# A streaming encoder step on eight cores: more places for the first weight tiles of the output projection, and one place of the ring for the last input quarters

## The chip, the cores and the metric

The kernel runs on the eight cores of one Trainium2 chip as one program. The metric is device time in microseconds (us), that of the slowest core. Each core has its own instruction streams: PE (TensorE, matmuls), ACT (ScalarE), DVE (VectorE), POOL (GpSimd) and SP (SyncE, which here does nothing but issue DMAs, one after the other, each behind its wait).

## The reference

One layer of an encoder for a prompt of 512 rows and 32 sample rows, all of width 2048. Cut to what matters here:

```python
xn = rms_norm(x, p['norm1_w'])
aq, ak, av, mq, mk, mv, mo, mi, mf = split_in(xn @ p['w_in'])     # input projection, 2048 x 7184
...                                                              # 8 attention heads, 8 mLSTM heads
x = x + jnp.concatenate([att, ml], axis=-1) @ p['w_out']          # output projection, 2048 x 2048
hn = rms_norm(x, p['norm2_w'])
x = x + jnp.square(jax.nn.relu(hn @ p['w_up'])) @ p['w_down']     # MLP, 2048 x 8192 and 8192 x 2048
```

The sample rows attend over a cache of 1024 keys and values besides. Everything is float32.

## The kernel before

Each core takes one attention head and one mLSTM head after the other for its own 64 prompt rows and (on four cores) 8 sample rows. Keys and values need all rows, so the input projection is done for all of them on every core. The matmuls run in a rounded type (float32r), and to keep the accuracy each weight is split in two: ACT copies it to a high part (`w_hi`, or the high half of `b_four`, `b_first`, `b_five`), DVE subtracts that from the weight and writes the low part, and PE multiplies high by high, high by low and low by high (`three_passes`). A weight therefore goes from DRAM to a raw place, from there through ACT and DVE to a converted buffer, and from there to PE. The raw place is free once DVE has written the low part.

**The input projection** streams 228 quarters of 128 x 512 (256 KB). SP loads them into `raw_a`, 4 tiles of 4 quarters (`load_quarter`, L504 to L509); ACT and DVE convert each into one of four quarters of `w_hi` and `w_lo` (L1047, L1398), PE runs 12 matmuls on it (L671). The table `QUARTER_SLOT` says which place of `raw_a` each quarter takes: all 16 in turn, but the last 20 only 8, so that two tiles of `raw_a` come free early. `BETWEEN_QUARTERS` names the quarters behind which SP puts one whole tile of what follows.

**What follows** is a list of 152 tiles of 128 x 2048 (1024 KB), `MIX` and then the MLP: 4 tiles of sample keys, 4 of sample values (PE uses these raw), 16 row tiles, that is rows of the output projection's weight, and 128 tiles of the MLP's weights. SP loads them in this order with `load` (L511 to L546). `slots()` deals them their places, a queue of places in which a place goes to the end when it is used; `LATER` names places that join at a given tile. Each first use waits for what stood in that memory before: `raw_x` lies over `x_parts` and waits for PE's last use of it, `raw_g` waits for the last head's output (`h_ready`), `raw_n` for the attention rows (`att_mixed`), `raw_r` for the second norm (`rstd2_ready`), since `x_res` lay there. Every later use waits until the tile before it is converted or, for keys and values, used.

Row tiles and MLP tiles are converted by halves (128 x 1024): `split_rows` on ACT (L1306) and on DVE (L1784). Six buffers for halves are used in turn (`b_half`, `B_HALVES`): `b_five`, `b_first`, two in `w_hi` and `w_lo`, `b_four`, the second of `b_first`. A half may be converted once PE has used the half six before it (`b_used`), and both engines run three tiles ahead of PE (`AHEAD`). PE uses a half with 6 matmuls at L908.

PE's order around the change: attention of the last head and over the cache (L862, L891) is put by hand between the row tiles 0 to 6; then row tiles 7 to 15. DVE adds `x_res` (loaded by POOL) to the result (L1832), PE transposes it, ACT and DVE split it to `mix_hi` and `mix_lo`, and the MLP starts: four tiles of `up`, then by turns `down` and `up` of 16 blocks. After the last tile of an up block DVE takes relu (L1849), ACT squares it (L1356), PE transposes the hidden rows (L1012), ACT and DVE split them (`hidden_high`, `hidden_low`). In the order of ACT and DVE these steps stand behind the conversion of the tile three further on.

Of the kernel before, what the change touches and what calls it, by code (L numbers as in the profile page):

```python
# [134 lines left out]
N_SLOT, R_SLOT = Z_SLOT + 1, Z_SLOT + 3  # L135
RING_B = R_SLOT + 1
# [5 lines left out]
QUARTER_SLOT = [s % RING_Q if s < LATE else (s - LATE) % 8 for s in range(A_QUARTERS)]  # L142
assert LATE % RING_Q == 0
BETWEEN_QUARTERS = {LATE + 2: 0, LATE + 5: 1, LATE + 8: 2, LATE + 10: 3}
B_HALVES = 6
AHEAD = B_HALVES // 2

LATER = {18: G_SLOT, 29: N_SLOT, 30: N_SLOT + 1, 41: R_SLOT}


def slots():

    order = [Z_SLOT, M_SLOT, 2, 3, 1, X_SLOT, X_SLOT + 1, 0] + [X_SLOT + i for i in range(2, RING_X)]
    ring = deque([M_SLOT, 2, 3, X_SLOT + 1, 1, 0, X_SLOT] + [X_SLOT + i for i in range(2, RING_X)])
    while len(order) < B_TILES:
        slot = LATER[len(order)] if len(order) in LATER else ring.popleft()
        order.append(slot)
        ring.append(slot)
    return order
# [3 lines left out]
FIRST_OF_ALL = len((Z_SLOT, M_SLOT)) + RING_A + RING_X  # L163
# [70 lines left out]
def build(nc, x_all, x_own, x_out, wgate, wproj, wcore, wmlp, smalls, masks, picks, c0_in, y_out, k_out, v_out, st_out, m_out, conv_out):  # L234
# [3 lines left out]
    with ctx:  # L238
# [42 lines left out]
        raw_a = sb("raw_a", [P, RING_A, TILE])  # L281
        w_hi, w_lo = sb("w_hi", [P, 4, QUARTER], f32r), sb("w_lo", [P, 4, QUARTER], f32r)
# [13 lines left out]
        with (nc.sbuf_tensor("x_res", [W, D_MODEL], f32) as x_res, nc.sbuf_tensor("x2", [W, D_MODEL], f32) as x2,  # L296
# [38 lines left out]
        with nc.sbuf_tensor("raw_n", [P, 2, TILE], f32) as raw_n:  # L335
            pass
# [38 lines left out]
        def b_half(part, half):  # L375

            i = half % B_HALVES
            if i in (2, 3):
                return (w_hi, w_lo)[part][:].rearrange("p a b -> p (a b)")[:, (i - 2) * HALF:(i - 1) * HALF]
            if i in (1, 5):  # L380
                return b_first[:, part, i // 5, :]
            return b_four[:, part, :] if i == 4 else (b_five_hi, b_five_lo)[part][:]
# [46 lines left out]
        def raw(b):  # L429
# [65 lines left out]
        last_loaded = [sem(f"last_loaded{i}") for i in range(4)]  # L495
# [5 lines left out]
        def _(sp):  # L501
# [9 lines left out]
            def load(b):  # L511
# [57 lines left out]
        def _(pool):  # L569
# [67 lines left out]
            pool.wait_ge(sT_done, 1)  # L637
# [4 lines left out]
        def _(pe):  # L642
# [285 lines left out]
            def project(i, sides=(0, 1)):  # L928
# [101 lines left out]
        def _(act):  # L1030
# [261 lines left out]
            def split_rows(i, sides=(0, 1)):  # L1292
# [3 lines left out]
                for half in (2 * i + side for side in sides):  # L1296
                    if half == 1:

                        act.wait_ge(quarter_done, A_QUARTERS)
                    elif half == 4:  # L1300

                        act.wait_ge(direct_done, 1)
                    if half >= B_HALVES:

                        act.wait_ge(b_used, half - B_HALVES + 1)
# [737 lines left out]
```

## Time and profile before

| what | us |
|---|---|
| runs of the kernel before: median, lowest | 978.89, 978.49 |
| the profiled execution, its own time | 980.11 |
| its span, slowest core (5) | 978.3 |
| spans of all cores | 972.3 to 978.3 |
| PE, DVE, ACT busy | 950.5, 700.3, 576.7 |

The span runs from the first to the last instruction of the slowest core; 1.8 us of the execution's own time lie outside it. Matmuls are pipelined and their ends are modelled, so a busy PE in the table is one that always had a matmul under way, not one at its peak. Idle time of an engine counts only where the chain of waits goes through it. The granted TensorE clock is 1.00 throughout, its upper level.

### The profile page before, as it was taken

What the parts mean: (1) busy time and instruction counts of PE and PEld (TensorE: products, weight loads), DVE (VectorE), ACT (ScalarE), POOL (GpSimd) and SP (SyncE); (2) the same over time, 40 slices, a digit from 0 to 9 for tenths busy, and PEclk for the clock granted to TensorE, in tenths of its full rate; (3) what the DMA queues carried; (4) which work ended last, traced back from release to release, by engine and by line L of the source; (5) the groups of instructions that cost most, each with busy time, mean ns of one, the idle gap of its engine ahead of it and who ended that gap; (6) DMA issues with size and microseconds to landing.
All of it is one profiled execution on the core that took longest, in us unless ns stands there. A gap on an engine that the chain in (4) does not pass through costs nothing.

```text
span 978.3 us, 12217 instructions; the slowest of 8 cores (972.3 to 978.3 us)
## 1 busy us (share of the span) xinstructions
PE 950.5 (97%) x4577; PEld 726.8 (74%) x4577; DVE 700.3 (72%) x1070; ACT 576.7 (59%) x875; POOL 21.6 (2%) x54
## 2 busy tenths in 40 slices
PE   6999999999999999999999999999999999999997
PEld 6987788777778888888888666677676676666664
DVE  6987764676585555555466468898888887878776
ACT  7756645445545343434354468777777776666664
POOL 1010200000000000000000000000000000000000
PEclk9999999999999999999999999999999999999999
DMA  9887752756555232615288999999999999999993
GB/s 273 250 236 216 182 153 75 163 143 159 152 164 147 86 89 83 159 40 147 82 269 267 306 313 339 343 340 327 344 345 332 340 337 341 338 339 339 341 342 136
DMA packets 58523, 229.22 MB, mean 234 GB/s; under 512 B 6992, under 2 KB 7632, under 8 KB 39040
## 3 DMA queue, kind: packets, MB, share of 16 engines
q1 hardware_dynamic: 56928, 224.55, 72.0%
q0 software_dynamic: 1248, 3.67, 3.0%
q8 instruction: 36, 0.59, 0.2%
q10 hardware_dynamic: 288, 0.22, 0.1%
q14 instruction: 23, 0.19, 0.1%
HBM read 227.05 MB, written 1.37 MB: 233 GB/s over the span
## 4 chain that ended last, share of the span: by engine, by line
PE 73%; DMA 18%; DVE 5%; ACT 3%; issue 1%; POOL 0%; SPq 0%; ACTq 0%
PE psum L671 31%; PE psum L908 20%; PE psum L689 6%; DMA raw_g<-in_mlp 4%; DMA raw_m<-in_mlp 4%; DMA raw_r<-in_mlp 4%; DMA raw_n<-in_mlp 3%; DMA raw_x<-in_mlp 3%; PE psum L674 3%; PE psum L653 3%; PE psum L891 1%; PE psum L862 1%; DVE b_five_lo L1784 1%; ACT b_five_hi L1306 1%; PE psum L780 1%
## 5 line engine op out<-in xcount | busy, mean ns | idle before, releaser
L671 PE MATMUL psum<-x_parts,w_hi 128*128 128x512 f32 x896 | 280.0, 394 | 0.2 <-DVE k_T L1538 0.2
L1047 ACT ACTIVATE w_hi<-raw_a 128x512 fp32r<-128x512 f32 (+1 forms) x228 | 140.4, 623 | 204.4 <-PE psum L671 166.8
L1398 DVE TENSOR_TENSOR w_lo<-raw_a,w_hi 128x512 fp32r<-128x512 f32 (+1 forms) x228 | 153.8, 684 | 139.1 <-ACT w_hi L1047 138.7
L671 PEld LDWEIGHTS psum<-x_parts,w_hi 128*128 128x128 f32 x896 | 165.8, 188 | 33.3 <-DVE k_T L1538 0.4
L671 PE MATMUL psum<-x_parts,w_lo 128*128 128x512 f32 x448 | 175.0, 391 | 0.0
L671 PEld LDWEIGHTS psum<-x_parts,w_lo 128*128 128x128 f32 x448 | 84.1, 188 | 18.2
L1784 DVE TENSOR_TENSOR w_lo<-raw_x,w_hi 128x1024 fp32r<-128x1024 f32 x56 | 66.6, 1221 | 16.5 <-ACT w_hi L1306 15.6
L908 PE MATMUL psum<-b_first,mix_hi 128*96 128x512 f32 x212 | 66.3, 394 | 0.0
L1306 ACT ACTIVATE w_hi<-raw_x 128x1024 fp32r<-128x1024 f32 x56 | 57.3, 1053 | 12.7 <-PE psum L908 6.5
L908 PE MATMUL psum<-b_first,hid_hi 128*96 128x512 f32 x172 | 53.9, 394 | 1.0 <-DVE b_first L1867 1.0
L1784 DVE TENSOR_TENSOR b_four<-raw_a,b_four 128x1024 fp32r<-128x1024 f32 x27 | 33.0, 1222 | 16.9 <-ACT b_four L1306 16.6
L908 PEld LDWEIGHTS psum<-b_first,mix_hi 128*96 128x96 f32 x212 | 34.0, 161 | 14.8
L908 PE MATMUL psum<-w_hi,mix_hi 128*96 128x512 f32 x108 | 43.3, 401 | 0.4 <-DVE mix_lo L1836 0.4
L908 PE MATMUL psum<-w_hi,mix_lo 128*96 128x512 f32 x108 | 42.5, 394 | 0.0
L908 PE MATMUL psum<-w_lo,mix_hi 128*96 128x512 f32 x108 | 42.5, 394 | 0.0
L908 PE MATMUL psum<-b_first,mix_lo 128*96 128x512 f32 x106 | 41.7, 393 | 0.0
L689 PE MATMUL psum<-w_hi,mine_hi 128*96 128x512 f32 x96 | 38.4, 400 | 1.8 <-DVE w_lo L1398 1.5
L1784 DVE TENSOR_TENSOR b_first<-raw_a,b_first 128x1024 fp32r<-128x1024 f32 x31 | 37.8, 1219 | 0.6
L1306 ACT ACTIVATE b_four<-raw_a 128x1024 fp32r<-128x1024 f32 x27 | 28.5, 1055 | 16.2 <-DMA raw_a<-in_mlp 8.7
L689 PE MATMUL psum<-w_hi,mine_lo 128*96 128x512 f32 x96 | 37.9, 395 | 0.0
L908 PEld LDWEIGHTS psum<-b_first,hid_hi 128*96 128x96 f32 x172 | 27.6, 161 | 13.7 <-DVE b_first L1867 1.9
L689 PE MATMUL psum<-w_lo,mine_hi 128*96 128x512 f32 x96 | 37.7, 392 | 0.0
(363 smaller groups left out, 1860.5 us busy)
## 6 DMA issues: line engine op xcount, KB each, us to landing
raw_a<-in_proj SPq DMA_DIRECT2D x224, 256.0 KB, 5.0
raw_x<-in_mlp SPq DMA_DIRECT2D x49, 1024.0 KB, 32.5
raw_a<-in_mlp SPq DMA_DIRECT2D x35, 1024.0 KB, 32.8
raw_n<-in_mlp SPq DMA_DIRECT2D x18, 1024.0 KB, 32.6
raw_x<-in_core SPq DMA_DIRECT2D x12, 1024.0 KB, 10.2
raw_m<-in_mlp SPq DMA_DIRECT2D x9, 1024.0 KB, 32.7
raw_a<-in_core SPq DMA_DIRECT2D x8, 1024.0 KB, 7.4
raw_g<-in_mlp SPq DMA_DIRECT2D x8, 1024.0 KB, 31.8
```

What stands on the lines that cost most here:

```text
L653: last = nc.tensor.matmul(out[:, half, :], w[:, s % 4, i * m:(i + 1) * m], x[:, k, half * HB:(half + 1) * HB], start=k == 0 and n_ == 0, s ...
L671: last = nc.tensor.matmul(one_bank(u), stationary, x[:, k, 0:SEQ], start=start, stop=stop)
L674: last = nc.tensor.matmul(out[:, half, :], stationary, x[:, k, half * HB:(half + 1) * HB], start=start, stop=stop)
L689: last = nc.tensor.matmul(psum[0:W, 4, :], x[:, k, :], w[:, s % 4, :], start=k == 0 and n_ == 0, stop=k == KT - 1 and n_ == 2)
L780: nc.tensor.matmul(psum[:, 5, 0:W], mv_tok[:, c, 0:DK], dec[:, c, :], start=c == 0, stop=False)
L862: last = nc.tensor.matmul(psum[:, 4, 0:SAMPLE_KEYS], q_all[:, h, :], tile[:, h * SAMPLE_KEYS:(h + 1) * SAMPLE_KEYS], start=h == 0, stop=h ...
L891: last = nc.tensor.matmul(out, sT[:, c, :], tile[:, c * 2 * DK:(c + 1) * 2 * DK], start=c == 0, stop=False)
L908: last = nc.tensor.matmul(out, x, b_half(part, half)[:, cols], start=start and n_ == 0, stop=stop and n_ == 2)
L1047: nc.scalar.activation(w_hi[:, s % 4, 0:n_], raw_quarter(s)[:, 0:n_], ACT.Copy).then_inc(hi_ready, 1)
L1306: nc.scalar.activation(b_half(0, half), raw(b)[:, half % 2 * HALF:(half % 2 + 1) * HALF], ACT.Copy).then_inc(b_hi_ready, 1)
L1398: nc.vector.tensor_tensor(w_lo[:, s % 4, 0:n_], raw_quarter(s)[:, 0:n_], w_hi[:, s % 4, 0:n_].bitcast(f32), ALU.subtract).then_inc(lo_read ...
L1784: nc.vector.tensor_tensor(b_half(1, half), raw(b)[:, half % 2 * HALF:(half % 2 + 1) * HALF], b_half(0, half).bitcast(f32), ALU.subtract).t ...
```

## The change

1. **Two tiles in `w_hi` and `w_lo`.** `raw_w` lies over them. Values 2 and 3 are loaded there when PE has done the last quarter (`quarter_done`), used raw, and the place is not used again for raw tiles. Until then the halves have four buffers instead of six (`HALF_IN`, a table in place of the remainder by six): from half 16, row tile 8, on there are six again, and halves 16 and 17 wait for PE's use of values 3.
2. **More places.** `raw_t` (used once, later overwritten by `x2`) and `raw_r` join with `raw_g` once the last head's output is there. `x_res` has moved over the first place of `raw_n`; so POOL loads it when the attention rows are mixed (`att_mixed`) and not after `sT_done`, and that place of `raw_n` joins only with `rstd2_ready`.
3. **The last 20 quarters** take turns in 4 places, one tile of `raw_a`, and a fifth whole tile goes out between them.
4. **Order on ACT and DVE.** The attention rows are split to high and low in two pieces, the first for two heads; row tile 8's halves stand on either side of `attended`; DVE's additions of `x_res` stand ahead of row tile 17's (the MLP's second) conversion; in the MLP relu, square and the hidden split stand ahead of the conversion of the tile three further on.
5. The last tile's four pieces count on `x_loaded` in place of semaphores of their own.

```diff
-QUARTER_SLOT = [s % RING_Q if s < LATE else (s - LATE) % 8 for s in range(A_QUARTERS)]
+QUARTER_SLOT = [s % RING_Q if s < LATE else (s - LATE) % 4 for s in range(A_QUARTERS)]
-BETWEEN_QUARTERS = {LATE + 2: 0, LATE + 5: 1, LATE + 8: 2, LATE + 10: 3}
-B_HALVES = 6
-AHEAD = B_HALVES // 2
-LATER = {18: G_SLOT, 29: N_SLOT, 30: N_SLOT + 1, 41: R_SLOT}
+BETWEEN_QUARTERS = {LATE + 2: 0, LATE + 5: 1, LATE + 8: 2, LATE + 10: 3, LATE + 12: 4}
+AHEAD = 3
+FIVE, FIRST, HIGH_W, LOW_W, FOUR, SECOND = range(6)
+SIX_FROM = 16
+def half_buffers():
+    order, ring = [], deque([FIVE, FIRST, FOUR, SECOND])
+    for half in range(2 * B_SPLIT):
+        if half == SIX_FROM:
+            ring.extendleft((LOW_W, HIGH_W))
+        order.append(ring.popleft())
+        ring.append(order[-1])
+    return order
+HALF_IN = half_buffers()
+def half_in_place_of(half):
+    return max((e for e in range(half) if HALF_IN[e] == HALF_IN[half]), default=None)
+LATER = {19: G_SLOT, 20: T_SLOT, 21: R_SLOT, 31: N_SLOT + 1, 43: N_SLOT}
...
+        with nc.sbuf_tensor("raw_w", [P, 2, TILE], f32) as raw_w:
+            pass
         w_hi, w_lo = sb("w_hi", [P, 4, QUARTER], f32r), sb("w_lo", [P, 4, QUARTER], f32r)
...
+                elif b < FIRST_OF_ALL and slot >= W_SLOT:
+                    sp.wait_ge(quarter_done, A_QUARTERS)
...
-                    if slot == G_SLOT:
+                    if slot in (G_SLOT, T_SLOT, R_SLOT):
                         sp.wait_ge(h_ready, HEADS)
-                    elif slot == R_SLOT:
+                    elif slot == N_SLOT:
                         sp.wait_ge(rstd2_ready, 1)
...
-            pool.wait_ge(sT_done, 1)
+            pool.wait_ge(att_mixed, 1)
             pool.dma_start(x_res[:], x_out).then_inc(res_loaded, 16)
...
+                    if half_in_place_of(half) is not None:
+                        act.wait_ge(b_used, half_in_place_of(half) + 1)
...
+                    elif HALF_IN[half] in (HIGH_W, LOW_W):
+                        act.wait_ge(direct_done, DIRECT.index((VALUES, 3)) + 1)
...
                 nc.vector.tensor_tensor(x2[:, s], out_bank(g), x_res[:, s], ALU.add).then_inc(x2_ready, 1)
+            split_rows(KT + AHEAD - 2)
...
             for i in range(KT, B_SPLIT):
-                if i + AHEAD < B_SPLIT - 1:
-                    split_rows(i + AHEAD)
                 for f in range(BLOCKS):
                     if i == KT + up_tile(f) + 3:
                         relu_norm(f)
                     if i == HIGH_AT[f]:
                         hidden_low(f)
+                if i + AHEAD < B_SPLIT - 1:
+                    split_rows(i + AHEAD)
```

The last two pieces are DVE's; ACT's loop is changed in the same way. What moves on the engines is seen in their orders (line, operation, what it writes and reads, shape, count). First SP, around the last quarters (`raw_a<-in_proj`), before:

```order
L509 DMA raw_a<-in_proj 128x512 x2
L546 DMA raw_a<-in_core 128x2048
L509 DMA raw_a<-in_proj 128x512 x9
L546 DMA raw_a<-in_core 128x2048
L546 DMA raw_x<-in_core 128x2048 x2
```

and in the change:

```order
L541 DMA raw_a<-in_proj 128x512 x2
L580 DMA raw_a<-in_core 128x2048
L541 DMA raw_a<-in_proj 128x512 x2
L580 DMA raw_a<-in_core 128x2048
L541 DMA raw_a<-in_proj 128x512 x7
L580 DMA raw_x<-in_core 128x2048 x2
```

The tile that stood behind all quarters (keys 2) now stands ahead of the last seven. Next SP behind the first tiles in `raw_x`, before:

```order
L546 DMA raw_x<-in_core 128x2048 x4
L546 DMA raw_m<-in_core 128x2048
L546 DMA raw_a<-in_core 128x2048 x2
L546 DMA raw_x<-in_core 128x2048
L546 DMA raw_a<-in_core 128x2048 x2
L546 DMA raw_g<-in_core 128x2048
L546 DMA raw_x<-in_core 128x2048 x5
L546 DMA raw_m<-in_mlp 128x2048
```

and in the change:

```order
L580 DMA raw_x<-in_core 128x2048 x4
L580 DMA raw_w<-in_core 128x2048 x2
L580 DMA raw_m<-in_core 128x2048
L580 DMA raw_a<-in_core 128x2048 x2
L580 DMA raw_x<-in_core 128x2048
L580 DMA raw_a<-in_core 128x2048
L580 DMA raw_g<-in_core 128x2048
L580 DMA raw_t<-in_core 128x2048
L580 DMA raw_r<-in_core 128x2048
L580 DMA raw_x<-in_core 128x2048
L580 DMA raw_a<-in_core 128x2048
L580 DMA raw_x<-in_mlp 128x2048 x4
```

The two places `raw_w` stand ahead of the second use of `raw_m`, and `raw_t` and `raw_r` beside `raw_g`, so the four places of `raw_x` that came last hold MLP tiles already. Last DVE at the last up block, before (`b_five_lo<-raw_r` is the conversion of the tile three further on):

```order
L1784 TENSOR_TENSOR b_four<-raw_a,b_four 128x1024
L1784 TENSOR_TENSOR b_first<-raw_a,b_first 128x1024
L1784 TENSOR_TENSOR b_five_lo<-raw_r,b_five_hi 128x1024
L1784 TENSOR_TENSOR b_first<-raw_r,b_first 128x1024
L1849 TENSOR_SCALAR relu<-psum,rstd 96x512
L1784 TENSOR_TENSOR w_lo<-raw_x,w_hi 128x1024 x2
```

and in the change, where that conversion is `b_five_lo<-raw_x`:

```order
L1822 TENSOR_TENSOR b_four<-raw_x,b_four 128x1024
L1822 TENSOR_TENSOR b_first<-raw_x,b_first 128x1024
L1822 TENSOR_TENSOR w_lo<-raw_x,w_hi 128x1024 x2
L1889 TENSOR_SCALAR relu<-psum,rstd 96x512
L1822 TENSOR_TENSOR b_five_lo<-raw_x,b_five_hi 128x1024
L1822 TENSOR_TENSOR b_first<-raw_x,b_first 128x1024
```

The relu stands one tile's conversion earlier.

## Rows read from the trace of the kernel before

**Rows 1.** The page, part 2: busy share of the DMA engines, 40 slices.

```profile
DMA  9887752756555232615288999999999999999993
```

**Rows 2.** Chain that ended last, in order of time: start us, us, what.

```profile
765.46 35.62 DMA raw_m<-in_mlp
...
956.67 14.83 PE psum L908 x63
```

**Rows 3.** Two stretches: us, busy us by engine (x instructions), PEclk, DMA share, GB/s.

```profile
615.00:825.00 210.00, 210.00 (x932) 146.54 (x931) 184.60 (x168) 160.59 (x169) 0.00 (x0) 1.00 1.00 338
825.00:975.00 150.00, 138.02 (x598) 92.92 (x596) 117.52 (x111) 97.19 (x106) 0.00 (x0) 1.00 0.91 312
```

**Rows 4.** The same columns: first core 2, then core 5 twice.

```profile
497.00:575.00 78.00, 77.94 (x385) 56.92 (x385) 42.75 (x70) 40.16 (x67) 0.53 (x1) 1.00 0.92 297
...
497.00:575.00 78.00, 77.94 (x385) 57.05 (x384) 42.11 (x71) 39.76 (x67) 0.53 (x1) 1.00 0.93 294
825.00:950.00 125.00, 115.49 (x503) 78.36 (x502) 98.98 (x91) 84.14 (x90) 0.00 (x0) 1.00 1.00 340
```

**Rows 5.** SP's DMA issues in order of time: start us, us, what, count.

```profile
490.42 0.80 SPq L546 DMA_DIRECT2D raw_x<-in_core  x2
...
511.09 0.33 SPq L546 DMA_DIRECT2D raw_m<-in_core  x1
519.75 2.72 SPq L546 DMA_DIRECT2D raw_a<-in_core  x2
...
526.86 7.98 SPq L546 DMA_DIRECT2D raw_a<-in_core  x2
...
557.39 0.33 SPq L546 DMA_DIRECT2D raw_m<-in_mlp  x1
564.50 0.80 SPq L546 DMA_DIRECT2D raw_a<-in_mlp  x2
```

**Rows 6.** Stretches of 5 us, columns as in rows 3.

```profile
480.00:485.00 5.00, 5.00 (x24) 4.14 (x23) 2.73 (x8) 1.97 (x4) 0.00 (x0) 1.00 0.00 0
520.00:525.00 5.00, 5.00 (x28) 4.11 (x27) 4.69 (x9) 0.92 (x2) 0.00 (x0) 1.00 0.62 192
535.00:540.00 5.00, 5.00 (x30) 3.90 (x29) 2.45 (x8) 3.61 (x6) 0.00 (x0) 1.00 0.75 224
565.00:570.00 5.00, 5.00 (x29) 3.52 (x29) 0.28 (x1) 1.69 (x6) 0.00 (x0) 1.00 0.79 257
```

**Rows 7.** Chain in 500 to 580 us, columns as in rows 2.

```profile
504.52 2.77 PE psum L671 x12
...
542.31 3.60 PE psum L891 x16
...
560.87 3.60 PE psum L891 x16
...
571.84 8.36 PE psum L908 x35
```

**Rows 8.** VectorE in order of time: start us, us, what [idle before].

```profile
530.43 0.26 DVE L1653 TENSOR_TENSOR ah<-psum,dabs 128x96 f32<-128x96 f32 x1
...
562.00 1.23 DVE L1784 TENSOR_TENSOR b_first<-raw_a,b_first 128x1024 fp32r<-128x1024 f32 x1
```

**Rows 9.** The page, part 6: issues, KB each, median us to landing.

```profile
raw_a<-in_proj SPq DMA_DIRECT2D x224, 256.0 KB, 5.0
...
x_res<-in_res POOLq DMA_DIRECT2D x1, 768.0 KB, 11.7
```

**Rows 10.** VectorE after the projection, columns as in rows 8.

```profile
593.79 2.47 DVE L1832 TENSOR_TENSOR x<-psum,x_res 96x512 f32<-96x512 f32 x4
```

**Rows 11.** All engines near the end, columns as in rows 8.

```profile
951.29 1.06 ACT L1306 ACTIVATE b_five_hi<-raw_r 128x1024 fp32r<-128x1024 f32 x1 [1.14 <-DMA raw_r<-in_mlp]
...
955.44 0.63 ACT L1356 ACTIVATE hid<-relu 96x512 f32<-96x512 f32 x1 [2.14 <-DVE relu L1849]
...
956.12 0.55 PE L1012 MATMUL psum<-ident,hid 96*128 96x96 f32 x4 [1.51 <-ACT hid L1356]
```

More of the change, by code:

```diff
@@ L141 @@
 LATE = A_QUARTERS - 20
-QUARTER_SLOT = [s % RING_Q if s < LATE else (s - LATE) % 8 for s in range(A_QUARTERS)]
+QUARTER_SLOT = [s % RING_Q if s < LATE else (s - LATE) % 4 for s in range(A_QUARTERS)]
 assert LATE % RING_Q == 0
-BETWEEN_QUARTERS = {LATE + 2: 0, LATE + 5: 1, LATE + 8: 2, LATE + 10: 3}
-B_HALVES = 6
-AHEAD = B_HALVES // 2
-LATER = {18: G_SLOT, 29: N_SLOT, 30: N_SLOT + 1, 41: R_SLOT}
+BETWEEN_QUARTERS = {LATE + 2: 0, LATE + 5: 1, LATE + 8: 2, LATE + 10: 3, LATE + 12: 4}
[14 more added lines that the diff above has]
+LATER = {19: G_SLOT, 20: T_SLOT, 21: R_SLOT, 31: N_SLOT + 1, 43: N_SLOT}
 def slots():
-    order = [Z_SLOT, M_SLOT, 2, 3, 1, X_SLOT, X_SLOT + 1, 0] + [X_SLOT + i for i in range(2, RING_X)]
-    ring = deque([M_SLOT, 2, 3, X_SLOT + 1, 1, 0, X_SLOT] + [X_SLOT + i for i in range(2, RING_X)])
+    order = [Z_SLOT, M_SLOT, 2, 3, 1, X_SLOT, X_SLOT + 1, 0] + [X_SLOT + i for i in range(2, RING_X)] + [W_SLOT, W_SLOT + 1]
+    ring = deque([M_SLOT, 2, 3, X_SLOT + 1, 1, X_SLOT, 0] + [X_SLOT + i for i in range(2, RING_X)])
     while len(order) < B_TILES:
@@ L295, in build @@
             pass
-        with (nc.sbuf_tensor("x_res", [W, D_MODEL], f32) as x_res, nc.sbuf_tensor("x2", [W, D_MODEL], f32) as x2,
+        with nc.sbuf_tensor("above_r", [P, TILE], f32), nc.sbuf_tensor("raw_t", [P, TILE], f32) as raw_t:
+            pass
+        with (nc.sbuf_tensor("over_r", [P, TILE], f32), nc.sbuf_tensor("x2", [W, D_MODEL], f32) as x2,
               nc.sbuf_tensor("past_mix_lo", [P, PAST_MIX_LO], f32), nc.sbuf_tensor("relu", [W, BLOCK], f32) as relu, nc.sbuf_tensor("hid", [W, 2, BLOCK], f32) as hid,
@@ L336, in build @@
             pass
+        with nc.sbuf_tensor("x_res", [W, D_MODEL], f32) as x_res:
+            pass
         with nc.sbuf_tensor("att_rows", [HEADS * QS, HEADS * DK], f32) as att_rows:
@@ L375, in b_half @@
         def b_half(part, half):
[L377 to L382, printed above, removed]
+            i = HALF_IN[half]
+            if i in (HIGH_W, LOW_W):
+                return (w_hi, w_lo)[part][:].rearrange("p a b -> p (a b)")[:, (i - HIGH_W) * HALF:(i - HIGH_W + 1) * HALF]
+            if i in (FIRST, SECOND):
+                return b_first[:, part, i // SECOND, :]
+            return b_four[:, part, :] if i == FOUR else (b_five_hi, b_five_lo)[part][:]
         def up_tile(f):
@@ L434, in raw @@
                 return {M_SLOT: raw_m[:, 0, :], G_SLOT: raw_g[:], Z_SLOT: raw_z[:], R_SLOT: raw_r[:]}[s]
+            if s == T_SLOT:
+                return raw_t[:]
+            if s >= W_SLOT:
+                return raw_w[:, s - W_SLOT, :]
             if s >= N_SLOT:
@@ L938, in project @@
                     pe.wait_ge(mix_lo_ready, 3)
+                elif i == HEADS + 2:
+                    pe.wait_ge(mix_lo_ready, 4)
                 for side in sides:
@@ L1337, in _ @@
             act.wait_ge(att_mixed, 1)
-            nc.scalar.activation(mix_hi[:, 0:HEADS, :], mix[:, 0:HEADS, :], ACT.Copy).then_inc(mix_hi_ready, 1)
-            for i in range(9, KT + AHEAD - 1):
+            nc.scalar.activation(mix_hi[:, 0:2, :], mix[:, 0:2, :], ACT.Copy).then_inc(mix_hi_ready, 1)
+            nc.scalar.activation(mix_hi[:, 2:HEADS, :], mix[:, 2:HEADS, :], ACT.Copy).then_inc(mix_hi_ready, 1)
+            for i in range(9, KT + AHEAD - 2):
                 split_rows(i)
+            split_rows(KT + AHEAD - 2)
             for g in range(4):
@@ L1372, in _ @@
                         hidden_high(f)
+                if i + AHEAD < B_SPLIT - 1:
+                    split_rows(i + AHEAD)
             for g in range(4):
                 half = 2 * (B_SPLIT - 1) + g // 2
-                act.wait_ge(last_loaded[g], 16)
+                act.wait_ge(x_loaded[g], 32)
                 if g % 2 == 0:
-                    act.wait_ge(b_used, half - B_HALVES + 1)
+                    act.wait_ge(b_used, half_in_place_of(half) + 1)
                 nc.scalar.activation(b_half(0, half)[:, g % 2 * QUARTER:(g % 2 + 1) * QUARTER],
@@ L1818, in _ @@
                                            op0=ALU.mult, op1=ALU.mult).then_inc(att_mixed, 1)
-            split_mix(3, slice(0, HEADS))
-            for i in range(9, KT + AHEAD - 1):
+            split_mix(3, slice(0, 2))
+            split_mix(4, slice(2, HEADS))
+            for i in range(9, KT + AHEAD - 2):
                 split_rows(i)
@@ L1863, in _ @@
                         hidden_low(f)
+                if i + AHEAD < B_SPLIT - 1:
+                    split_rows(i + AHEAD)
             def last_low(g):
```

26 lines of the change are left out of this document (12 added, 14 removed).

## Prediction

> **What bounds the kernel now.** I read the share of the DMA engines in 40 slices, then the chain that ended last, then busy time by stretch, then SP's issues in the one stretch that was left.
>
> The DMA digits show two halves: from 1 to 9 tenths, mostly 5, while the input projection runs, and 9 almost without a break in the second half [rows 1]. From 765 us on the chain's long pieces are single weight tiles on their way (35.62 us from issue to landing), and PE comes back only for the last 14.83 us [rows 2]. So PE carries the middle and the DMA the end. Between 615 and 825 us PE is busy 210.00 of 210 us; between 825 and 975 it is busy 138.02 of 150, so 12.0 us are idle, while the DMA still moves at full rate [rows 3]. Late tiles could come up to 12.0 us sooner before PE is the bound again.
>
> When the last tile comes is settled much earlier. A 1.049 MB tile at the 340 GB/s of 825 to 950 us takes 3.08 us; between 497 and 575 us the rate is only 294 [rows 4], from 615 on it is 338 [rows 3]. What is lost there is never made up, as the queue is full ever after. The reason stands in SP's issues: every load waits for its place, and places come free late. Tiles go out at 490.42, then one at 511.09 and the next at 519.75; one at 526.86 and the next some 7.7 us later; one at 557.39 and the next at 564.50 [rows 5]. Behind each gap the DMA share drops: 0.62 at 520 to 525, 0.75 at 535 to 540, 0.79 at 565 to 570 [rows 6].
>
> **The change part by part.** The profiled execution took 980.11 us, its span is 978.3 (1.8 lies around it), and the median of the runs is 978.89, 1.2 below it. The sum is made on 980.11.
>
> *How large the holes are, three ways.* By bytes: (340 - 294) / 340 x 78 us = 10.6 us [rows 4]. By tiles: from the issue at 490.42 to the one at 564.50, both into a dry queue, 20 tiles go out; 20 x 3.08 is 61.6 us, x_res (0.79 MB at 340 GB/s) 2.3, together 63.9 of 74.1, so 10.2 us [rows 5]. By share: the stretch is 93% busy, so 0.07 x 78 = 5.5 us [rows 4]. The share counts slow packets as busy, and x_res, 96 rows on another queue, still has to be moved. I take 9 us, close to the tile count; 5.5 and 10.6 are the ends.
>
> *Does the new order fill them?* Call a weight tile of the output projection a row tile. Two tiles (values 2 and 3) are now loaded into w_hi and w_lo as soon as PE is done with the input projection: its last twelve matmuls end at 507.29 (504.52 + 2.77 [rows 7]), when two or three older tiles are still in flight. The reused raw_m comes behind them. That is two tiles, 6.2 us of transfer, before the wait that ends at 519.75, so the first hole closes. Three more, raw_g, raw_t and raw_r, wait only for the last head's output, written at 530.43 to 530.69 [rows 8]: 9.2 us of transfer ahead of the wait for values 0 (PE is done with it at 545.91 [rows 7]), and the second and third hole close. To check the later places I count on: with a queue that never runs dry, the n-th tile from the issue at 490.42 on lands near 496 + 3.1 n (2.3 more after x_res), and the next has to be issued some 3 us before. Held against the times at which the trace before frees the places, most come 2 to 8 us ahead of need. Tightest is row tile 8's place, the 26th tile: wanted by 570.5, free at 570.1 by the sum on half buffers below. Two more, behind the conversions at 602 to 607 us, have less than 1 us in hand, so a miss there costs tenths. I count the 9 us as gained.
>
> *The last 20 quarters in one place.* What it buys is one tile (keys 2) issued some quarters earlier, where it was the last one before the issue at 490.42. But at 480 to 485 us the DMA share is 0.00 [rows 6], and the next tiles wait for PE to leave x_parts, not for the DMA. So it gains 0. What could it cost? A quarter place is used again after four quarters of 2.77 us matmuls, 11.1 us [rows 7]; a quarter lands 5.0 us after its issue [rows 9], 8.1 behind a whole tile. That fits by 3 us, and PE has four converted quarters in w_hi and w_lo besides. Cost 0; if that cover went, about 1 us for each of the five tiles put between.
>
> *Four half buffers for the first 16 halves.* A half may be converted only after PE has used the one four before it. Row tile 7 now waits for row tile 5, as row tile 8 did before; that conversion ended at 563.23 [rows 8], and PE comes to row tile 7 one tile (2.8 us) before row tile 8, which starts at 571.84 [rows 7]. Row tile 8 waits for values 3, done at 564.47 [rows 7]: with ACT's copies ahead of it, its halves take 1.06 on ACT and 1.23 on DVE [rows 8, 11], done near 568.0 and 570.1, against 571.8 and 573.2. Cost 0 by 3 us of cover.
>
> *x_res later.* On POOL's queue it landed 11.7 us after its issue [rows 9]. It now goes out when the attention rows are mixed, some 2 us before 571.84 [rows 7], and lands at about 582; behind four tiles then queued (4 x 3.08, and 2.3 of its own) at 585. DVE's additions began at 593.79 [rows 10] and may now begin 1 to 2 us sooner. Behind it on POOL stands only the wait for the small outputs. Cost 0.
>
> *DVE's additions ahead of row 17's conversion.* Two halves, 2.4 us of DVE, move from ahead of the additions (593.79, 2.47 us long [rows 10]) to behind them, ahead of mix_lo, for which PE's first MLP tile waits. The additions cannot all use the room, as the last one waits for PE's last projection matmul. So that tile comes 0 to 2.4 us late; I take 1.2. On a path with 12 us in hand: 0.
>
> *relu and the hidden split ahead of conversions.* In steady state PE does not wait there. At the end it does: at 956.12 PE had waited 1.51 us for the last hid, because ACT's square stood behind a conversion whose tile landed at 951.2, and ACT itself waited 2.14 us for DVE's relu [rows 11]. In the new order relu and square run before that conversion. I take 1.5 us; the ends are 0 and 2.1.
>
> Sum: 980.11 - 9 - 1.5 = 969.6; on the median's scale 968.4, said as **968.5**. That uses 10.5 of the 12.0 us that PE leaves.
>
> **The rivals.**
> *New holes, half the gain.* SP issues in order, and the tiles around 593 to 607 us wait for conversions that DVE now makes 1.2 us later; if the queue runs dry there, or the true size of the holes is what the share says, 5.5 us are left and the end gains nothing: 973.4, say 974. For it: the two places with less than 1 us in hand. Against: a conversion that is 1.2 us late makes a hole of about that size, not of 4 us.
>
> *No gain, because the memory behind the DMA is the limit.* Then a hole on one core is bandwidth that another core uses, and filling all holes makes every tile slower. But the eight cores dip in the same stretch, core 2 to 297 GB/s and core 5 to 294 [rows 4], so no core uses another's holes. Time if it held: 978.5.
> The Trainium skill (HBM Reference, Specifications (TRN2)) says that the two cores of a domain share its bandwidth, so that a core streaming alone runs well above its share; by that rule alone filled holes would be worth less than their width, at worst 0 and 978.5. The equal dips speak against the worst case here.
>
> *PE becomes the bound.* If all holes fill and the end is smooth, the gain stops at PE's 12.0 us: 966.9, or 965.5 if PE's own waits between 575 and 625 us shrink too.
>
> *Slower: PE starves on four half buffers.* If the conversions of row tiles 2 to 8 came on PE's path, each tile would cost one half's 1.06 + 1.23 = 2.3 us, 16 us together. From 12 us of PE delay on, it decides; 4 us over gives 983. For it: row tile 7's conversion runs straight after row tile 5's use. Against: up to row tile 8 PE is full of attention matmuls between row tiles, and the cover is 3 to 5 us each time.
>
> *The change does not do what it says* holds for the single place alone: worth 0 in my sum already.
>
> **How the numbers follow.** Forecast 0.63; half the gain 0.16; no gain 0.07; PE bound 0.08; slower 0.06. The likeliest case's own range is 966 to 972. The range given goes from 964.5 (the PE bound, and 1 us for what differs between executions) to 976 (the half gain and 2 us): what lies outside is no gain, slower, and little else. Two per cent, about what a measurement of this kernel can tell from no change, is 19.6 us: faster by that would need more than PE's 12.0 us, 0.02; slower by that needs 32 us of PE delay, 0.02; within, 0.96.
>
> **What would show it.** Right: DMA at 330 GB/s or more in each 5 us from 500 to 610, where now 192 and 224 stand; PE's first idle time in the MLP some 30 tiles later than 825 us; the last tile landed about 9 us earlier; the wait at L1012 gone at the end. The single place: quarters convert as before, PE's input projection ends at 507 within 0.5 us. Wrong: dips that only moved (after 570 or 600), a rate below 330 with a full queue (then memory is the bound), PE waiting on a conversion between 520 and 575, or x_res later than 593.

## The result and the profile after

The change took 970.11 us (median of four runs, 969.49 to 970.33). Beside the kernel before on the same chip its ratio is 0.9911, 95% interval [0.9887, 0.9935]: 8.7 us of 978.5, between 6.4 and 11.1. Ratios here leave out executions in which cores of one die ran at a lower clock, so they, and not the medians, are compared. The profiled execution took 970.26 us against 980.11. Forecast were 968.5, with 964.5 to 976.0 as the range: the time lies in it, 1.6 us later than said. It also lies within two per cent, on which 0.96 stood; but two per cent was called "about what a measurement of this kernel can tell from no change", and here the interval tells 0.9% from nothing.

First the page, part 2: the DMA digits that answer [rows 1].

```profile
DMA  8887762656555333206469999999999999999994
```

The slices up to the 16th are much as before. The 22nd slice (508 to 533 us) is a 9 already, where 8 stood, and 9 holds from there on. Then stretches (us, busy us by engine, PEclk, DMA share, GB/s) that answer [rows 3, 4]: core 5 twice, and core 2.

```profile
497.00:575.00 78.00, 78.00 (x387) 57.52 (x386) 42.02 (x77) 38.27 (x68) 1.07 (x2) 1.00 0.97 331
825.00:950.00 125.00, 125.00 (x557) 87.44 (x556) 108.11 (x101) 92.73 (x101) 0.00 (x0) 1.00 1.00 340
...
497.00:575.00 78.00, 78.00 (x387) 57.43 (x386) 42.07 (x71) 38.83 (x67) 1.08 (x2) 1.00 0.97 332
```

294 GB/s have become 331. At 340 GB/s that is (331 - 294) / 340 x 78 = 8.5 us of transfer gained, against the 9 of the forecast. All eight cores went from 293 to 297 GB/s to 330 to 333 in this stretch. Later the rate is what it was (338 and now 341 in 615 to 825). And PE, 115.49 of 125 us busy in 825 to 950 before, is busy all 125.00.

SP's issues (start us, us, what, count), answering [rows 5]:

```profile
491.94 0.80 SPq L580 DMA_DIRECT2D raw_x<-in_core  x2
...
508.85 0.81 SPq L580 DMA_DIRECT2D raw_w<-in_core  x2
...
532.24 0.33 SPq L580 DMA_DIRECT2D raw_g<-in_core  x1
532.62 0.66 SPq L580 DMA_DIRECT2D raw_t<-in_core  x1
533.32 0.46 SPq L580 DMA_DIRECT2D raw_r<-in_core  x1
...
564.80 7.11 SPq L580 DMA_DIRECT2D raw_a<-in_mlp  x2
```

The first pair goes out 1.5 us later than before (490.42); the reason follows at e1. The two tiles in raw_w go out at 508.85, and raw_g, raw_t and raw_r together at 532 to 533. The last row is a pair of which the second waited 6.8 us for row tile 8's place. What these issues do to the rate, in stretches of 5 us (answering [rows 6]; the last two are for the clock):

```profile
520.00:525.00 5.00, 5.00 (x28) 4.01 (x27) 4.86 (x10) 2.05 (x4) 0.00 (x0) 1.00 1.00 336
535.00:540.00 5.00, 5.00 (x27) 3.80 (x27) 3.94 (x10) 3.08 (x6) 0.00 (x0) 1.00 1.01 339
565.00:570.00 5.00, 5.00 (x27) 2.98 (x26) 1.23 (x1) 2.68 (x5) 0.00 (x0) 1.00 1.00 347
570.00:575.00 5.00, 5.00 (x25) 3.60 (x24) 3.82 (x6) 4.09 (x8) 0.53 (x1) 1.00 0.63 238
595.00:600.00 5.00, 2.38 (x20) 1.92 (x19) 5.00 (x11) 4.08 (x17) 0.00 (x0) 0.88 1.00 339
600.00:605.00 5.00, 5.00 (x13) 3.32 (x12) 4.41 (x12) 4.94 (x8) 0.00 (x0) 0.50 1.00 342
```

The three dips (192, 224 and 257 GB/s) are filled. One is new, 238 at 570 to 575: (340 - 238) / 340 x 5 = 1.5 us. It stands where the forecast called its check tightest, at row tile 8. The sign asked for, 330 GB/s or more in each 5 us from 500 to 610, is not met everywhere: 500 to 520 stand at 316 to 324 and 575 to 585 at 308 and 293, with the DMA engines 96% busy or more.

Now the chain from 566 us on (start us, us, what):

```profile
570.51 22.96 PE psum L942 x99
...
593.57 1.32 DVE x L1871 x2
...
596.27 2.27 DVE w_lo L1822 x2
598.54 0.91 DVE mix_lo L1876 x4
...
599.50 19.70 PE psum L942 x72
...
947.06 14.56 PE psum L942 x63
```

From 765 us on this chain held long DMA pieces before [rows 2]; now it holds none behind 566 us. PE, and for 5.9 us DVE between the projection and the MLP, carry it. In it stands row 17's conversion, `w_lo`, 2.27 us, which the change moved from ahead of the additions to between them and `mix_lo`. PE there, in the kernel before and in the change (idle time in brackets):

```profile
594.52 2.34 PE L984 MATMUL psum<-ident,x 96*128 96x96 f32 x16 [0.22 <-DVE x L1832]
597.22 0.47 PE L908 MATMUL psum<-w_hi,mix_hi 128*96 128x512 f32 x1 [0.36 <-DVE mix_lo L1836]
...
595.38 1.49 PE L1020 MATMUL psum<-ident,x 96*128 96x96 f32 x16
599.50 1.17 PE L942 MATMUL psum<-b_four,mix_hi 128*96 128x512 f32 x2 [2.62 <-DVE mix_lo L1876]
```

PE waits 2.62 us for mix_lo, 0.36 before, and its first MLP matmul comes 2.3 us later (599.50 against 597.22). Of these, 0.9 us are older: the transposes of x already begin at 595.38 and not at 594.52. Then the granted clock stands at its lower level, 0.50 (1.2 GHz), from 600 to 605 us, and the first six MLP tiles take 19.70 us. Does any of that reach the end, or does the DMA set it? Twelve runs follow. All ratios are to the kernel before on the same chip; 0.0010 is 1 us.

### The profile page after: what moved, and what is told of

The parts are those of the page before. It is cut to its first block, busy times and chain, and to the rows that moved or that the text cites. A ratio compares the mean times of both kernels' runs of the same rounds, so it can differ in the third digit from the quotient of the medians.

```text
span 968.4 us, 12222 instructions; the slowest of 8 cores (963.3 to 968.4 us)
## 1 busy us (share of the span) xinstructions
PE 949.1 (98%) x4577; PEld 729.6 (75%) x4577; DVE 697.5 (72%) x1071; ACT 573.9 (59%) x876; POOL 21.6 (2%) x54
## 4 chain that ended last, share of the span: by engine, by line
PE 93%; DVE 3%; ACT 1%; DMA 1%; issue 0%; POOL 0%; SPq 0%; ACTq 0%; DVEq 0%
PE psum L942 41%; PE psum L705 29%; PE psum L723 6%; PE psum L708 3%; PE psum L687 3%; PE psum L925 1%; PE psum L896 1%; DMA raw_a<-in_proj 1%; DVE w_lo L1436 1%; PE psum L814 1%; PE psum L794 1%; PE psum L796 1%; PE psum L812 1%; PE psum L803 1%; ACT w_hi L1083 1%; PE psum L1048 1%
## 5 line engine op out<-in xcount | busy, mean ns | idle before, releaser
L942 PE MATMUL psum<-b_first,mix_hi 128*96 128x512 f32 x224 | 71.2, 399 | 0.0
L1822 DVE TENSOR_TENSOR b_first<-raw_x,b_first 128x1024 fp32r<-128x1024 f32 x47 | 57.3, 1219 | 0.1
L1341 ACT ACTIVATE b_first<-raw_x 128x1024 fp32r<-128x1024 f32 x47 | 49.5, 1053 | 2.6 <-PE psum L942 2.6
L942 PE MATMUL psum<-b_first,mix_lo 128*96 128x512 f32 x112 | 44.6, 398 | 0.0
L1822 DVE TENSOR_TENSOR w_lo<-raw_n,w_hi 128x1024 fp32r<-128x1024 f32 x32 | 37.7, 1220 | 4.1 <-ACT w_hi L1341 4.1
L942 PE MATMUL psum<-b_four,mix_hi 128*96 128x512 f32 x112 | 36.5, 408 | 2.6 <-DVE mix_lo L1876 2.6
L1822 DVE TENSOR_TENSOR b_five_lo<-raw_x,b_five_hi 128x1024 fp32r<-128x1024 f32 x28 | 34.2, 1220 | 6.4 <-ACT b_five_hi L1341 6.4
L942 PE MATMUL psum<-w_hi,mix_hi 128*96 128x512 f32 x96 | 38.3, 399 | 0.0
L942 PE MATMUL psum<-w_lo,mix_hi 128*96 128x512 f32 x96 | 38.0, 395 | 0.0
L942 PE MATMUL psum<-w_hi,mix_lo 128*96 128x512 f32 x96 | 37.8, 394 | 0.0
## 6 DMA issues: line engine op xcount, KB each, us to landing
raw_x<-in_core SPq DMA_DIRECT2D x8, 1024.0 KB, 11.1
```

What stands on the lines that cost most here:

```text
L942: last = nc.tensor.matmul(out, x, b_half(part, half)[:, cols], start=start and n_ == 0, stop=stop and n_ == 2)
L1341: nc.scalar.activation(b_half(0, half), raw(b)[:, half % 2 * HALF:(half % 2 + 1) * HALF], ACT.Copy).then_inc(b_hi_ready, 1)
L1822: nc.vector.tensor_tensor(b_half(1, half), raw(b)[:, half % 2 * HALF:(half % 2 + 1) * HALF], b_half(0, half).bitcast(f32), ALU.subtract).t ...
```

## The experiments

Three theories. **D**: the landing of the last tiles sets the end, and what it gained in the first holes is the gain; PE's delays cost nothing. **P**: PE's early delays set the end now. **K**: the tile that the single place sends out early is part of the gain.

**e1, eight places for the last 20 quarters again.**

```diff
-QUARTER_SLOT = [... (s - LATE) % 4 for s in range(A_QUARTERS)]
+QUARTER_SLOT = [... (s - LATE) % 8 for s in range(A_QUARTERS)]
-BETWEEN_QUARTERS = {..., LATE + 10: 3, LATE + 12: 4}
+BETWEEN_QUARTERS = {..., LATE + 10: 3}
```

> The change, but the last 20 quarters take turns in 8 places again and keys 2 goes out behind them, as before. Theory P (with the holes filled PE is the bound from the first row tile to the end, and the single place holds quarter 12 of the last 20 back: ACT wanted it at 470.96 us before, it landed at 468.06 behind a whole tile, and ACT took it at 472.86): 0.5 to 0.9 us faster than the change, about 969.4. Theory D (the last landing still sets the end, PE's small delays are absorbed): no difference, 970.1. Theory K (the fifth early tile is what fills part of the holes): 1 to 3 us slower than the change.

Ratio 0.9928 [0.9913, 0.9943]: 1.7 us slower than the change, with intervals that overlap, so the single place is worth between nothing and 2 us: P, which wanted e1 faster, finds no support in it, and K stays open. It has a price of its own. ACT in the change, and PE's busy time from 465 to 475 us in the change (in e1 it is 10.00):

```profile
472.86 0.63 ACT L1083 ACTIVATE w_hi<-raw_a 128x512 fp32r<-128x512 f32 x1 [3.96 <-DMA raw_a<-in_proj]
```

```profile
465.00:475.00 10.00, 9.61 (x47) 7.74 (x47) 3.54 (x8) 3.40 (x8) 0.00 (x0) 1.00 0.59 211
```

A quarter behind a whole tile comes late, ACT waits for the DMA, PE loses 0.39 us on this core. On others it is more: core 7 in e9, the change again, waits at the same place for `v_new`, which ACT writes behind that quarter:

```profile
475.16 1.10 PE L794 MATMUL psum<-k_T,q_blk 128*128 128x512 f32 x2 [1.90 <-ACT v_new L1205]
```

```profile
475.00:480.00 5.00, 4.84 (x17) 3.81 (x18) 0.91 (x3) 1.60 (x6) 0.00 (x0) 0.67 0.37 105
```

The clock falls there too, PE ends the input projection at 510.75 us (507.30 on core 5 before), and this core is the slowest of e9. The kernel before, e1 and e4 have eight places, and no core of theirs waits there. So the forecast's 3 us of cover did not hold. That neither e1 nor e4 is faster for it says that the end is held elsewhere as well.

On core 5 of the change the projection ends at 508.82, 1.5 us later than before. Only 0.4 of that is this wait: its first matmul starts at 9.28 us against 8.33, a difference as large as between the cores of one execution (8.20 to 9.32).

**e2, e3, e4: PE's delay at the MLP's start taken away.** e2 puts the four half conversions of the MLP's second and third tile between the four groups of `mix_lo`, e3 restores the order of before, e4 is e1 and e2 together.

```diff
 e2
-            split_rows(KT + AHEAD - 2)
             for k in range(KT):
...
+                if k % 4 == 3:
+                    split_rows(KT + AHEAD - 2 + k // 8, (k // 4 % 2,))
-            split_rows(KT + AHEAD - 1)
 e3
-            for i in range(9, KT + AHEAD - 2):
+            for i in range(9, KT + AHEAD - 1):
...
-            split_rows(KT + AHEAD - 2)
             for k in range(KT):
```

> The change, but behind the additions DVE writes mix_lo in four groups of four, with the four half conversions of MLP tiles 2 and 3 between the groups, so PE's first MLP tile no longer waits for a whole conversion. Theory P: PE's idle time of 2.62 us before its first MLP tile falls below 1 us, the granted clock does not fall to its lower level there, PE's tiles come about 3.8 us earlier, and the end comes 1.5 to 2 us earlier, where the last landing (956.2 us) becomes the bound: about 968.3. Theory D: PE's tiles come earlier in the middle, the end does not move: 970.1.

> The change, but DVE converts the second MLP tile ahead of the additions again, as before. Theory P: PE's idle time before its first MLP tile is 0.4 to 0.6 us as in the kernel before, the clock falls on fewer cores, 1.5 to 2 us faster than the change, about 968.4. Theory D: no difference, 970.1.

> e1 and e2 together. Theory P: the last landing becomes the bound, PE waits for tiles again near the end; 2 to 2.5 us faster than the change, about 967.8. Theory D: no difference, 970.1.

Ratios 0.9918 [0.9906, 0.9930], 0.9924 [0.9912, 0.9936] and 0.9918 [0.9905, 0.9931]. In the profiled executions the clock stayed at 1.00 around 600 us on every core, and PE's wait for mix_lo fell to 1.2, 0.4 and 1.2 us; the time did not move. P falls as the whole answer. What holds the end in e2 is in its chain (core 0):

```profile
903.87 35.08 DMA raw_x<-in_mlp
...
942.43 0.67 DVE relu L1888
...
943.66 1.05 ACT b_five_hi L1341
...
944.74 1.24 DVE b_five_lo L1822
...
946.02 14.80 PE psum L942 x63
```

A tile lands at 938.95, and from there to the end nothing is idle for long. The conversion behind it stands behind relu and square, and PE waits 1.3 us for it at 946.02: the wait for the last hid is gone, and the new order has put one for a conversion in its place.

**e5, without the two places over w_hi and w_lo** (and with six half buffers from the start).

```diff
-    order = [...] + [W_SLOT, W_SLOT + 1]
+    order = [...]
...
-    order, ring = [], deque([FIVE, FIRST, FOUR, SECOND])
+    order, ring = [], deque([FIVE, FIRST, HIGH_W, LOW_W, FOUR, SECOND])
...
-LATER = {19: G_SLOT, 20: T_SLOT, 21: R_SLOT, 31: N_SLOT + 1, 43: N_SLOT}
+LATER = {17: G_SLOT, 18: T_SLOT, 19: R_SLOT, 31: N_SLOT + 1, 43: N_SLOT}
```

> The change without the two places over w_hi and w_lo; six half buffers from the start, as before; raw_g, raw_t and raw_r take the 17th to 19th tile. Theory D (the last landing sets the end, and holes ahead of 575 us were what moved it): the first hole comes back. Before moved 287, 192 and 269 GB/s in the three stretches of 5 us from 515 to 530 where 340 can flow, that is (53 + 148 + 71) / 340 x 5 = 4.0 us; the 1.5 us that the change still loses at 570 to 575 may go, as row tile 8 need no longer wait for values 3. Last landing 2.5 to 4 us later than in the change, end 972.5 to 974. Rival R (the gain comes from the order on ACT and DVE in the MLP, not from places): as the change, 970.

Ratio 0.9956 [0.9942, 0.9969], 4.4 us slower than the change: 974.3 by the median, just above what D expected. SP's issues and the stretch where the first hole is back:

```profile
512.08 0.33 SPq L578 DMA_DIRECT2D raw_m<-in_core  x1
520.74 1.39 SPq L578 DMA_DIRECT2D raw_a<-in_core  x2
```

```profile
520.00:525.00 5.00, 5.00 (x28) 4.00 (x27) 4.86 (x10) 1.91 (x3) 0.00 (x0) 1.00 0.56 170
```

**e6, without raw_t, raw_r only from the 44th tile.**

```diff
-LATER = {19: G_SLOT, 20: T_SLOT, 21: R_SLOT, 31: N_SLOT + 1, 43: N_SLOT}
+LATER = {19: G_SLOT, 31: N_SLOT + 1, 43: N_SLOT, 44: R_SLOT}
```

> The change without raw_t, and with raw_r joining only at the 44th tile, as x_res did let it before. Theory D: two tiles fewer can be on their way from 532 us on until row tile 8's place comes free near 571, and the queue is dry there already in the change; so up to two tiles of 3.08 us, 6.2 us, are lost by 575, less what the queue had in hand: last landing 4 to 6 us later, end 974 to 976. Rival R (the order on ACT and DVE brought the gain): 970.

Ratio 0.9980 [0.9971, 0.9989], 6.7 us slower than the change: 976.4 by the median, just above what D expected. The holes:

```profile
545.00:550.00 5.00, 5.00 (x22) 2.75 (x21) 2.45 (x3) 0.90 (x1) 0.00 (x0) 1.00 0.57 211
570.00:575.00 5.00, 5.00 (x23) 3.54 (x22) 4.16 (x6) 4.34 (x8) 0.53 (x1) 1.00 0.49 120
```

Either group of places taken away gives back about half of the gain or more (4.4 and 6.7 of 8.7 us; that they sum to more than the whole would follow if a late tile is no longer covered by the other group, which no run shows). R, that the order on ACT and DVE brought the gain, falls: both runs keep that order.

**e7, relu, square and hidden split behind the conversions again.**

```diff
             for i in range(KT, B_SPLIT):
+                if i + AHEAD < B_SPLIT - 1:
+                    split_rows(i + AHEAD)
                 for f in range(BLOCKS):
...
-                if i + AHEAD < B_SPLIT - 1:
-                    split_rows(i + AHEAD)
```

> The change with one part undone: in the MLP the conversion of the tile three further on stands again ahead of relu, square and the hidden split, on ACT and DVE. My prediction's term: 1.5 us later (0 to 2.1), so 971.5, with PE's wait for the last hid back. Rival R: it carries the gain, 977 to 979. Rival 0: nothing, 970, because PE then waits for the last hid where in the change it waits for a conversion that stands behind relu, or because PE's last 18 us are without a gap either way.

Ratio 0.9926 [0.9910, 0.9942], 1.5 us slower than the change by the middle, with an interval that also holds nothing: not settled by the time. PE's waits from 825 us on (line, releaser, us in total, times, longest) show what the order does, in e7 and then in the change:

```profile
PE psum L942 <- DVE hid_lo L1893: 2.1, 2, 1.4
PE psum L1048 <- ACT hid L1394: 1.2, 1, 1.2
PE psum L942 <- DVE w_lo L1907: 1.0, 2, 0.7
```

```profile
PE psum L942 <- DVE w_lo L1907: 0.9, 2, 0.7
```

**e8 and e11, 2.1 MB less to move**, on e2 and on the change. Four MLP tiles are loaded only by half, so part of the MLP works on older data: these two kernels leave work out and serve only to show where PE's bound lies.

```diff
+                if b in (60, 70, 80, 90):
+
+                    sp.dma_start(raw(b)[:, 0:HALF], src[:, 0:HALF]).then_inc(raw_loaded[SLOT_OF[b]], 16)
+                    return
                 sp.dma_start(raw(b), src).then_inc(raw_loaded[SLOT_OF[b]], 16)
```

> e2 (mix_lo in four pieces, PE 4 us earlier than in the change) with four MLP tiles loaded only by half, so 2.1 MB less to move; the other half of each keeps older data, so this part of the MLP is computed on wrong weights. Theory D alone (the DMA sets the end and PE has room): 2.1 MB at 340 GB/s are 6.2 us, end 5 to 6 us earlier, 964 to 965. Theory B (the two bounds have met: PE's steady 2.83 us a tile from 822.5 us at its 96th MLP tile gives the same end as the landings, within 1 to 1.5 us): end 1 to 1.5 us earlier, 968.5 to 969, while the last landing comes several us earlier.

> The change with four MLP tiles loaded only by half, 2.1 MB less to move (that part of the MLP on older weights). e8 did this to the kernel whose PE is 4 us earlier and came to 966.9. Theory B (PE's 4 us, lost to the additions' place and to the clock, are hidden only because the DMA ends late): here PE holds the end, 969.5 to 970.5 on the cores that dip, so about as the change. Rival D (the delay at 600 us is made up by PE later anyway): 967.

e8: 0.9884 [0.9868, 0.9901], 3.3 us faster than e2, between what D alone (5 to 6) and B, that the two bounds have met (1 to 1.5), expected. e11: 0.9910 [0.9897, 0.9924], as the change itself. So with the DMA lighter the end lies near 966.9 without the delay at 600 us and near 969.4 with it (0.9884 and 0.9910 of 978.2). The two intervals just touch, and e8's chain still goes through one tile on its way (34.94 us from 901.14), so PE's own bound without the delay may lie lower. Within e11 the cores say the same: where the projection ended at 506.5 to 507.0 us, the two cores whose clock fell at 600 us end at 966.2, the two others at 963.3 and 963.8. PE from 825 to 950 us in e8, then in e11:

```profile
825.00:950.00 125.00, 124.69 (x554) 87.09 (x553) 106.53 (x99) 92.61 (x100) 0.00 (x0) 1.00 0.98 335
```

```profile
825.00:950.00 125.00, 125.00 (x556) 87.56 (x555) 108.23 (x101) 93.14 (x102) 0.00 (x0) 1.00 0.98 335
```

In e11 PE is full and 2.1 MB less buy nothing: PE holds the end of the change on the cores that were delayed. In e2 PE is early and the DMA holds the end, at the same time. In the change both are seen in one execution: core 5 ends by PE at 968.4, and core 3 at 967.3 with a tile in its chain:

```profile
904.39 34.21 DMA raw_x<-in_mlp
```

Both bounds stand about a microsecond from each other.

**e9, the change again**, as the standard for e10, e11 and e12.

> The change itself, as the standard for the three kernels beside it: 970, its own ratio 0.991 again.

Ratio 0.9915 [0.9900, 0.9930], 8.3 us of 978.2. Its profile has two cores that tell of the clock. Stretches of core 1, then core 0:

```profile
595.00:600.00 5.00, 2.38 (x7) 1.61 (x7) 5.00 (x17) 5.00 (x16) 0.00 (x0) 0.68 0.98 328
600.00:605.00 5.00, 5.00 (x16) 3.41 (x15) 4.41 (x6) 4.27 (x7) 0.00 (x0) 0.64 1.05 341
...
595.00:600.00 5.00, 2.38 (x19) 1.85 (x18) 5.00 (x14) 4.89 (x18) 0.00 (x0) 1.00 1.01 329
600.00:605.00 5.00, 5.00 (x23) 3.47 (x22) 4.40 (x9) 4.94 (x7) 0.00 (x0) 1.00 0.99 341
```

PE stands idle for the same 2.62 us on both; the clock fell on one. The long wait is not needed for it either. In the kernel before, core 0 waited 0.35 us there, and its clock fell as well:

```profile
595.00:600.00 5.00, 4.50 (x20) 3.03 (x20) 5.00 (x20) 4.94 (x18) 0.00 (x0) 0.73 0.97 346
```

**e10, PE kept busy in that wait** with three matmuls whose result nothing reads.

```diff
+            for i in range(3):
+                nc.tensor.matmul(psum[:, 3, :], ident[:], mix[:].rearrange("p a b -> p (a b)")[:, 0:BLOCK], start=True, stop=True)
```

> The change with three idle matmuls (ident by mix into a bank of PSUM that nothing reads) behind the transposes of x, where PE stood 2.62 us for mix_lo before the granted clock fell to 0.50. Theory K (the idle time let the clock fall): no stretch at 0.50 around 600 us on any core, PE's 25th MLP tile 2 to 4 us earlier on the cores that had dipped, less what the idle matmuls last beyond the wait. Rival: the clock falls for another reason, and dips at 597 to 605 us stay on most cores. The end, by the landings: 969 to 970 either way.

No core's clock fell at 600 us, and over the whole of e10's five executions every core's mean clock is 0.999 or 1.000; in the eight of the change (with e9) two to seven cores of each stand at 0.998 or below. The chain, in e10 and, for the same 72 matmuls with some of them at half clock, in e11:

```profile
600.28 16.91 PE psum L942 x72
```

```profile
599.45 19.69 PE psum L946 x72
```

The lower clock costs 2.8 us of PE on a core that has it. Ratio 0.9922 [0.9909, 0.9934]: the end did not move, as the chain of e10's slowest core goes through two tiles on their way, as e2's does.

**e12, e2 with row tile 8's conversion ahead of attended**, the version that should beat both.

```diff
-            split_rows(8, (0,))
+            split_rows(8)
             attended()
-            split_rows(8, (1,))
```

> e2 (mix_lo in four pieces) and besides ACT converts both halves of row tile 8 ahead of its step attended, so that the place is free near 570.2 and not 571.4: the last hole, 193 GB/s at 570 to 575 in e2, shrinks by 1.2 us. Theory B: the last landing 1.2 us earlier and PE's own bound at 966.9 (e8), so 968.5 to 969.3, the fastest of all. Rival: mix_hi 0.3 us later, PE waits for it, and no gain: 970.

Ratio 0.9915 [0.9901, 0.9928]. The hole shrank, on core 7 from 177 GB/s in e2 to

```profile
570.00:575.00 5.00, 5.00 (x25) 3.60 (x24) 3.54 (x5) 3.63 (x7) 0.53 (x1) 1.00 0.74 285
```

that is (285 - 177) / 340 x 5 = 1.6 us of transfer; of it 0.3 show against e2, and 0.0 against e9. A gain of 1.2 us, as expected, could not be told from none with an interval of 1.3 to either side. Of the kernels that compute the whole layer none is measurably faster than the change.

## Why the prediction was right or wrong

*The holes, 9 us.* Right in mechanism and near in size: 8.5 us by the bytes from 497 to 575 us, and e5 and e6 bring the holes back one group at a time, with the time. The tile ahead of the last landed as much sooner; ACT's conversion of it, before and after:

```profile
962.99 2.01 ACT L1306 ACTIVATE w_hi<-raw_n 128x1024 fp32r<-128x1024 f32 x2 [0.46 <-DMA raw_n<-in_mlp]
```

```profile
953.52 1.07 ACT L1341 ACTIVATE b_four<-raw_a 128x1024 fp32r<-128x1024 f32 x1 [0.43 <-DMA raw_a<-in_mlp]
```

9.5 us on this core. The rival that the memory behind the DMA is the limit did not show: cores 2 and 5 rose together, from 297 and 294 to 332 and 331 GB/s, and the other six with them. The Trainium skill (HBM Reference, Specifications (TRN2)) has the two cores of a domain share its bandwidth; that share did not make filled holes worth less here.

*The check on the later places.* Missed at one: row tile 8's place was to be free at 570.1 and the tile issued by 570.5; it went out some 6.8 us after 564.80. The reckoning of the conversion itself was right: it had the two halves done 2.1 us apart, and they are. But both came 1.4 us late, since PE was 1.55 us late with values 3 (566.02 against 564.47), as it had been since the projection's end. DVE in the change (the last row answers [rows 10]):

```profile
568.20 1.23 DVE L1822 TENSOR_TENSOR w_lo<-raw_a,w_hi 128x1024 fp32r<-128x1024 f32 x1 [3.42 <-ACT w_hi L1341]
570.33 1.23 DVE L1822 TENSOR_TENSOR w_lo<-raw_a,w_hi 128x1024 fp32r<-128x1024 f32 x1 [0.91 <-ACT w_hi L1341]
...
593.57 2.70 DVE L1871 TENSOR_TENSOR x<-psum,x_res 96x512 f32<-96x512 f32 x4 [1.24 <-PE psum L942]
```

It cost 1.5 us of transfer on this core. On core 1, whose projection ended at 506.48, the place was free at 569.22, and 570 to 575 us stand at 341 GB/s without a hole. The forecast timed this place by PE as it was before, with 0.4 us to spare; a start that differs by 1 us between executions is more than that.

*Four half buffers, 0.* PE is busy 78.00 of 78 us from 497 to 575. Right. *The single place, 0.* Missed on some cores: the cover of 3 us fell short, and PE waited 0.2 to 1.9 us (0.39 on core 5 of the change, 1.90 with a fall of the clock on core 7 of e9). The sign "PE's input projection ends at 507 within 0.5 us" failed: 508.82 on core 5, 506.48 to 508.82 over the cores, up to 510.75 in e9. In the time it does not show (e1, e4). *x_res, 0.* Right, but the additions begin at 593.57, not 1 to 2 us sooner: DVE waits for PE there.

*DVE's additions ahead of row 17's conversion: "On a path with 12 us in hand: 0".* This is the step that failed. The size of the delay was near: from the first transpose of x to the first MLP matmul PE took 4.12 us instead of 2.70, 1.4 more, where 1.2 was taken. What was wrong is the price of 0. The same 12 us were given to the gain (10.5 of them) and to this delay; with the gain spent, 1.5 us were in hand. Against these stand the 1.4 us, the 0.9 us by which PE was late already, and, on five of eight cores, the clock's fall, up to 2.8 us, for which the sum had no line. So PE came to hold the end on such cores: on core 5 its chain has no wait for a tile from 566 us on. The time came near the forecast only because PE's bound, with these delays, came out about a microsecond from the DMA's, which is luck: e2, e3 and e10 take the delay away and stay where they are, and with 2.1 MB less it is worth 0.0026, 2.5 us (e11 against e8, with intervals that just touch).

*relu and hidden ahead of conversions, 1.5 us.* The wait at the last hid is gone, as said. What it is worth was not settled (e7: 0 to 3 us), and in e2's chain its price is seen, 1.3 us for a conversion behind relu. On the profiled execution the last whole tile lands 9.5 us sooner and the time is 9.85 us shorter, so 0.4 of the 1.5 can be there, though PE and not that tile ended last on this core. Counted so, the holes gave 0.5 more than the 9 and this term 1.1 less than the 1.5. The forecast had 0.7 us too much on the profiled execution (969.6 against 970.26), 1.6 on the medians.

*The rivals.* PE as the bound, given 0.08 and 966.9, is where e8 went, 966.9. The change ran into it at about 969.4, by the delay. The truth lies between the forecast and this rival: PE's bound and the DMA's met. Half the gain, no gain and slower did not come.

*The chances.* "Two per cent, about what a measurement of this kernel can tell from no change" was the other wrong step. The interval here is 0.24% to either side, and 0.09 to 0.17% in the twelve runs: a forecast of 1.1% faster should have stood on the side of a measured gain.

## What to carry to other kernels

Room on a second engine can be spent once: subtract every small delay of that engine from the room before the gain is measured against it, and say what is left. Where a transfer stream is full to the end, look for idle transfer time ahead of the point at which it fills, and count it by tiles and by bytes; here 8.5 us of transfer filled in came with 8.7 us of time. When two bounds have met, taking either away alone shows nothing; make one of them artificially light, as with the 2.1 MB, to see where the other lies.

## What the runs showed of the hardware

Behind PE's wait of 2.62 us the granted clock fell to 0.50, its lower level, on core 5 of the change, and six tiles then took 19.7 in place of 16.9 us. It is not certain: in the change it came at this place on five cores of eight in one execution and on two in another (e9), with the same idle time. Nor does the length of the wait tell alone: on core 0 of the kernel before it came behind 0.35 us (0.73 in 595 to 600 us, where core 5 shows 1.00), and with waits of 1.16 us (e2) on no core. With three idle matmuls in the gap (e10) it came on none either. Why one core's clock falls and its neighbour's does not stays open. And filling the DMA's holes on all eight cores left the rate of each at 339 to 341 GB/s from 825 to 950 us, as before: what one core did not use in the holes, no other had used.
